# Norm squares added in pairs on GpSimd, and another order of attention's units

### What is the reference?

```python
def _rmsnorm(x, g):
    x32 = x.astype(jnp.float32)
    y = x32 * lax.rsqrt(jnp.mean(x32 * x32, axis=-1, keepdims=True) + EPS)
    return (y * g.astype(jnp.float32)).astype(x.dtype)
...
    for layer in range(DEPTH):
        if layer == N_A_LAYERS:
            k, v = _shared_kv(x, c, pos, p)
...
        h = _modulate(_rmsnorm(x, p['norm_g'][layer, 0]), sh1, sc1)
        x = x + 0.5 * g1[:, None, :] * _swiglu(h, ...)
        h = _modulate(_rmsnorm(x, p['norm_g'][layer, 1]), sh2, sc2)
        if layer < N_A_LAYERS:
            y, st = _short_conv_mixer(h, ...)
        else:
            q = _rope((h @ p['attn_w_q'][j]).reshape(bt, t, N_HEADS, HEAD_DIM), pos)
            y = _window_attention(q, k, v, pos, k_buf, v_buf, p['attn_sinks'][j]) @ p['attn_w_o'][j]
        x = x + g2[:, None, :] * y
        h = _modulate(_rmsnorm(x, p['norm_g'][layer, 2]), sh3, sc3)
        x = x + 0.5 * g3[:, None, :] * _swiglu(h, ...)
    y = _rmsnorm(x, p['final_norm_g'])
```

### What was edited?

In the norms of the three sub-layers of layer 0 (in the first one for tiles 2 to 4 only) and in the shared key/value norm of tiles 1 to 3, ScalarE squares the odd rows into an F32 buffer, GpSimd squares the even rows into another and adds the two into the BF16 buffer, and TensorE sums four such pairs instead of eight squares. A sum then stands behind the next pair. The first norm's tiles 0 and 1, the other key/value tiles and the norms of layer 1 keep eight sums. In attention, each step lists transposes and values in front of the next scores, and on VectorE the held-back projections are also emptied in front of each `av`.

```diff
@@ def span
+  "sp": 2.2 * w
@@ def squares(nm, t)
+        paired = nm.sub == (0, 0) and t.ti > 1 or nm.sub in ((0, 1), (0, 2)) or nm.sub == "kv" and t.ti in (1, 2, 3)
         out = []
         for j in range(8):
+            if paired and j % 2 == 1:
+                out.append(Unit("sq", t, j, norm=nm))
+                out.append(Unit("sp", t, j, norm=nm))
+                if j > 1:
+                    out.append(Unit("nm", t, j - 2, norm=nm))
+            elif not paired:
+                out.append(Unit("sq", t, j, norm=nm))
+                if j:
+                    out.append(Unit("nm", t, j - 1, norm=nm))
+        out.append(Unit("nm", t, 7, norm=nm))
+        for u in out:
+            u.paired, u.pool = paired, not paired and nm.sub not in ((0, 0), (1, 2), "final") and u.i % 2 == 0
+        return out
@@ def att(s)
-        return [stream[s - lag][stage] for lag, stage in ((-1, 0), (0, 1), (1, 2), (3, 3), (4, 4)) if 0 <= s - lag < len(stream)]
+        return [stream[s - lag][stage] for lag, stage in ((3, 3), (4, 4), (-1, 0), (0, 1), (1, 2)) if 0 <= s - lag < len(stream)]
@@ def behind_maxima(order)
+        if u.kind == "av":
+            out += held
+            held = []
         out.append(u)
         if u.kind == "as":
             out += held
@@ block.tensor, nm
+                    first = u.i == (1 if u.paired else 0)
...
+                    e.matmul(bank("N", 0)[:, :t.n], ONES[:, :], SQ[u.no % 2][:, :t.n], start=first, stop=u.i == 7).then_inc(sq_used, 1)
@@ block.scalar
+                elif kind == "sq" and u.paired:
+                    e.wait_ge(*u.x)
+                    if u.sp:
+                        e.wait_ge(sqp_full, u.sp)
+                    e.activation(out=SF[u.i % 2][:, :t.n], in_=X[:, u.i, t.c0:t.c0 + t.n], func=AF.Square).then_inc(sf_full, 1)
@@ block.gpsimd
+                elif kind == "sp":
+                    e.wait_ge(*u.x)
+                    if u.sp_before:
+                        e.wait_ge(sqp_full, u.sp_before)
+                    xs = X[:, u.i - 1, t.c0:t.c0 + t.n]
+                    e.tensor_tensor(out=SF[0][:, :t.n], in0=xs, in1=xs, op=ALU.mult).then_inc(sf_own, 1)
+                    if u.no >= 2:
+                        e.wait_ge(sq_used, u.no - 1)
+                    e.wait_ge(sf_full, u.sf)
+                    e.wait_ge(sf_own, u.sp)
+                    e.tensor_tensor(out=SQ[u.no % 2][:, :t.n], in0=SF[0][:, :t.n], in1=SF[1][:, :t.n], op=ALU.add).then_inc(sqp_full, 1)
```

More of the change, by code:

```diff
@@ L73, in span @@
     return {"gu": 3.6 * w, "dn": 0.22 * f * w, "cina": 3.6 * w, "cinb": 1.8 * w, "co": 0.45 * w, "kk": 1.8 * w, "vv": 0.9,
-            "qq": 1.8 * w, "oo": 1.8 * w, "sq": 0.6 * w, "rs": 2.6 + 1.2 * w, "hh": 0.95 * w, "hs": 4.0, "yo": 0.75 * w, "ada": 0.5}.get(u.kind, 0.0)
+            "qq": 1.8 * w, "oo": 1.8 * w, "sq": 0.6 * w, "sp": 2.2 * w, "rs": 2.6 + 1.2 * w, "hh": 0.95 * w, "hs": 4.0, "yo": 0.75 * w, "ada": 0.5}.get(u.kind, 0.0)
 def spread(main, side, end=1.0):
@@ L433, in build @@
         PR = [sb("pr%d" % i, [128, 1024], BF16) for i in range(2)]
-        KV = sb("KV", [128, 9220], BF16)
+        KV = sb("KV", [128, 9280], BF16)
         RS = [sb("rs%d" % i, [128, 512], F32) for i in range(2)] + [PR[1][:, :].bitcast(F32)]
@@ L445, in build @@
         ZB = [PR[i][:, :].rearrange("p (c n) -> p c n", c=2) for i in range(2)]
+        SF = [KVF[:, 3616 + 512 * i:4128 + 512 * i] for i in range(2)]
         KO = PR[0][:, 0:512].bitcast(F32).rearrange("p (c n) -> p c n", c=2)
@@ L472, in build @@
         sq_full, sqp_full, sq_used, rs_full = sem("sq_full"), sem("sqp_full"), sem("sq_used"), sem("rs_full")
+        sf_full, sf_own = sem("sf_full"), sem("sf_own")
         tmp_full, h_done, hs_done = sem("tmp_full"), sem("h_done"), sem("hs_done")
@@ L547, in build @@
         z_end, z_no = {}, {}
-        sq_of, n_sq_by = {}, [0, 0]
+        sq_of, n_sq_by, sums_end = {}, [0, 0], []
+        n_sf = n_sp = last_sp = n_nm = 0
         ab_md, mod_md = {}, {}
@@ L616, in build @@
             if u.kind == "sq":
-                if u.i == 0:
-                    sums_no[u.norm.no, ti] = n_sq // 8
+                u.x, u.sp = x_now[ti, u.i], last_sp
+                if u.paired:
+                    n_sf += 1
+                else:
+                    u.no = n_sq
+                    n_sq += 1
+                    n_sq_by[u.pool] += 1
+                    sq_of[u.no] = (sqp_full if u.pool else sq_full, n_sq_by[u.pool])
+            if u.kind == "sp":
+                n_sp += 1
+                u.x, u.sf, u.sp, u.sp_before = x_now[ti, u.i - 1], n_sf, n_sp, last_sp
                 u.no = n_sq
                 n_sq += 1
-                n_sq_by[u.pool] += 1
-                sq_of[u.no] = (sqp_full if u.pool else sq_full, n_sq_by[u.pool])
-                u.x = x_now[ti, u.i]
+                n_sq_by[1] += 1
+                last_sp = n_sq_by[1]
+                sq_of[u.no] = (sqp_full, last_sp)
             if u.kind == "nm":
-                u.N = sums_no[u.norm.no, ti]
-                u.no = 8 * u.N + u.i
+                u.N, u.no = len(sums_end), n_nm
+                n_nm += 1
+                if u.i == 7:
+                    sums_end.append(n_nm)
             if u.kind == "rs":
@@ L817, in _ @@
                 elif kind == "nm":
-                    if u.i == 0 and u.N >= 1:
+                    first = u.i == (1 if u.paired else 0)
+                    if first and u.N >= 1:
                         e.wait_ge(n_read, u.N)
                     e.wait_ge(*sq_of[u.no])
-                    e.matmul(bank("N", 0)[:, :t.n], ONES[:, :], SQ[u.no % 2][:, :t.n], start=u.i == 0, stop=u.i == 7).then_inc(sq_used, 1)
+                    e.matmul(bank("N", 0)[:, :t.n], ONES[:, :], SQ[u.no % 2][:, :t.n], start=first, stop=u.i == 7).then_inc(sq_used, 1)
                 elif kind == "kk":
@@ L957, in _ @@
                 elif kind == "rs":
-                    e.wait_ge(sq_used, 8 * (u.no + 1))
+                    e.wait_ge(sq_used, sums_end[u.no])
                     if u.free:
@@ L1217, in _ @@
                         e.wait_ge(cso_out, 32)
+                    if blk == 10:
+                        e.wait_ge(sqp_full, last_sp)
                     if (t.ti == 4 and u.i == 3) or (t.ti == 0 and u.i == 0):
```

### Where does the old version spend its time?

How to read it: one execution, slowest core, us unless ns; L and a number is a source line. 1 busy time by engine, 2 the same in 40 slices (tenths; PEclk the granted TensorE clock), 3 DMA queues, 4 the chain that set the end, 5 groups by cost and what they waited for, 6 DMA issues and landing times.

```text
span 3087.1 us, 47928 instructions; the slowest of 8 cores (3066.3 to 3087.1 us)
## 1 busy us (share of the span) xinstructions
PE 2750.1 (89%) x15832; PEld 1348.3 (44%) x15832; DVE 1619.1 (52%) x3070; ACT 860.9 (28%) x1699; POOL 428.8 (14%) x502
## 2 busy tenths in 40 slices
PE   2899999979996999999867999999678779999986
PEld 1344554434443455454423444454344434444443
DVE  2345444567885444444554555445666745464445
ACT  3411111242124311111344111114577654111123
POOL 1100000110001000000121100000677620000000
PEclk9789999989998999999988999999899989999998
DMA  9333312223422444132200536422200022122202
GB/s 192 92 50 60 55 23 47 42 35 57 74 42 54 74 70 69 31 60 35 42 14 7 96 57 101 67 47 35 53 3 15 9 34 42 21 42 42 42 14 103
DMA packets 39245, 158.06 MB, mean 51 GB/s; under 512 B 3616, under 2 KB 7328, under 8 KB 29344
## 3 DMA queue, kind: packets, MB, share of 16 engines
q0 software_dynamic: 24336, 127.12, 24.9%
q1 hardware_dynamic: 14672, 27.88, 3.1%
HBM read 272.52 MB, written 13.51 MB: 93 GB/s over the span
## 4 chain that ended last, share of the span: by engine, by line
PE 72%; DVE 8%; issue 7%; ACT 5%; POOL 4%; DMA 3%; DVEq 1%; ACTq 0%; POOLq 0%; SPq 0%
PE bk L752 48%; PE bk L787 19%; DVE TMPA L1079 2%; DVE X L1010 2%; PE bk L821 2%; DMA ring<-wffn 1%; PE bk L804 1%; POOL TMPA L1301 1%; ACT Hb L968 1%; ACT sq L956 1%; ACT adar L979 1%; POOL ab L1319 1%; DMA adar<-wada 1%; DVE TMPA L1211 1%; PE bk L887 1%
## 5 line engine op out<-in xcount | busy, mean ns | idle before, releaser
L752 PE MATMUL bk<-Hb,ring 128*128 128x512 bf16 (+2 forms) x8720 | 1805.6, 360 | 43.3 <-DVE TMPA L1211 14.0
L752 PEld LDWEIGHTS bk<-Hb,ring 128*128 128x128 bf16 x8720 | 825.2, 99 | 920.6 <-issue 146.0
L787 PE MATMUL bk<-ab,ring 128*128 128x512 bf16 (+2 forms) x3520 | 767.5, 358 | 32.1 <-DVE X L1010 16.7
L1109 DVE TENSOR_TENSOR ab<-sg,bk 128x512 bf16<-128x512 f32 (+2 forms) x440 | 273.4, 621 | 985.5 <-PE bk L752 872.4
L942 ACT ACTIVATE sg<-bk 128x512 f32<-128x512 f32 (+2 forms) x440 | 238.5, 542 | 1524.2 <-PE bk L752 1519.7
L1010 DVE SCALAR_TENSOR_TENSOR X<-bk,Gb,X 128x512 f32<-128x512 f32 x768 | 566.8, 749 | 127.9 <-PE bk L787 80.8
L787 PEld LDWEIGHTS bk<-ab,ring 128*128 128x128 bf16 x3520 | 327.8, 99 | 380.5 <-issue 81.5
L821 PE MATMUL bk<-sq,ONES 128*128 128x512 bf16 (+2 forms) x280 | 104.1, 408 | 162.8 <-ACT sq L956 127.7
L968 ACT ACTIVATE Hb<-TMPA,MODALL,Ab 128x512 bf16<-128x512 f32 (+1 forms) x256 | 188.0, 769 | 215.3 <-DVE TMPA L1079 208.4
L1286 POOL DMA_DIRECT2D adar<-wada x72 | 38.5, 535 | 1038.6 <-PE bk L752 780.0
L1079 DVE TENSOR_TENSOR TMPA<-X,rs 128x512 f32<-128x512 f32 (+1 forms) x240 | 162.7, 706 | 30.4 <-POOL ab L1319 14.1
(11 more groups left out here) (113 smaller groups left out, 1216.0 us busy)
## 6 DMA issues: line engine op xcount, KB each, us to landing
ring<-wffn POOLq DMA_DIRECT2D x60, 1024.0 KB, 16.2
adar<-wada POOLq DMA_DIRECT2D x74, 512.0 KB, 5.9
X<-xin SPq DMA_DIRECT2D x4, 2048.0 KB, 15.5
ring<-wconv POOLq DMA_DIRECT2D x8, 1024.0 KB, 12.7
y<-X SPq DMA_DIRECT2D x8, 1024.0 KB, 4.2
ring<-wffn POOLq DMA_DIRECT2D x12, 512.0 KB, 9.9
ring<-wada POOLq DMA_DIRECT2D x6, 512.0 KB, 16.7
adar<-rope SPq DMA_DIRECT2D x4, 512.0 KB, 4.1
```

The source lines that it names most:

```text
L752: ins = e.matmul(out, w(kk), mv(kk), start=kk == 0, stop=kk == 7)
L787: ins = e.matmul(b[:, :t.n], Wd[:, f, u.i * 128:(u.i + 1) * 128], AB[u.ab % 2][:, f, :t.n], start=f == 0, stop=f == F - 1)
L1109: e.tensor_tensor(out=AB[u.ab % 2][:, u.i, :t.n], in0=SG[u.sg % 2][:, :t.n], in1=bank("U", u.U)[:, :t.n], op=ALU.mult).then_inc(u_read, 1)
```

### What were the times without the change?

| | |
|---|---|
| time, median of three runs | 3074.25 us (3072.79 to 3075.64) |
| the profiled execution's own time | 3088.66 us |
| its span, slowest core | 3087.1 us |
| TensorE matmul busy | 2750.1 us, 89% |
| VectorE busy | 1619.1 us, 52% |
| ScalarE busy | 860.9 us, 28% |
| GpSimd busy | 428.8 us, 14% |
| chain of waits that ended last | TensorE 72%, VectorE 8%, issue 7%, ScalarE 5%, GpSimd 4% |

### What happened to the run time?

New time over old: 1.0166, so slower.

| | before | after |
|---|---|---|
| time, median | 3074.94 us | 3127.68 us (3115.83 to 3129.35) |
| ratio, 95% interval | | 1.0166 (1.0134 to 1.0197) |
| the profiled execution's own time | 3088.66 us | 3115.83 us |
| its span, slowest core (3) | 3087.1 us | 3114.3 us |
| its span on core 0 | 3068.2 us, clock 0.957 | 3109.5 us, clock 0.949 |

A forecast was written before the change was run, and what follows sets the result against it. TensorE was taken to set the pace outside the norm handovers, at about 0.22 us per matmul, idling in handovers and attention. Terms: 14 + 15 - 6 + 5 = 28 us off, about 3046 us, between 3018 and 3077.

The forecast's parts named there:

- 64 sum matmuls fewer, 14 us off: In 16 norm passes over a tile, sum matmuls are halved, 64 fewer at 0.22 us each: 14 us off.
- A sum stands a pair behind its square, so a third of the wait for ScalarE goes, 15 us off: From 560 to 1060 us, sums wait 46.4 us, 43.2 for ScalarE squares; about a third goes, 15 us off.
- GpSimd's second pass, 6 us back: In paired norms, GpSimd gives two passes per pair, about 8 us more per tile, tight in short steps: 6 us back.
- Attention, 5 us off: In attention, projections emptied in order free banks sooner, but maxima behind values make exponentials later: net 5 us off.
- The other side: Squares wait for additions, stalling TensorE 2 us in 16 passes; late maxima hold 70 score steps 0.3 us: 3085 us, slower 0.14.

The follow-up runs named there:

- pairing, short span for GpSimd's work: The pairing without attention's new order, a pair's GpSimd work entered as 0.6 instead of 2.2 when side work is spread over matmuls: 3132.83 us, ratio 1.0191.

### Why was the prediction wrong?

The forecast was 3046 us, 28 us faster, from four terms. The kernel came out 51 us slower. The main cause is that GpSimd's second pass over every pair of rows paces the sums that TensorE waits for in order: with the pairing alone the kernel takes 3107.85 us (ratio 1.0102), with the pairing and only one GpSimd pass per pair 3078.87 us (1.0010). That is 29 of the 31 us that the pairing costs. The second cause is attention's order on VectorE: the new order of attention alone gives a ratio of 1.0032, 10 us, and with the maxima put first again on VectorE 0.9993.

The two parts, timed apart, come to 1.34%. The profiled execution of the kernel after, 3115.83 us, is longer than the kernel before by about as much. Its three other executions took 3126 to 3129 us: in each, two or three of the cores needed 3123 to 3128 us at a granted clock of 0.939 to 0.943, the others 3105 to 3118. No trace of these was kept, so what the other 0.3% is stays open.

Where the pairing's time goes is seen in the four stretches of the trace in which a norm is handed on: the first norm, feed-forward to convolution, convolution to feed-forward, and the shared key/value norm. Summed over the four, on core 1, in us:

| kernel | length | TensorE busy | idle in front of sums | idle in front of other matmuls |
|---|---|---|---|---|
| before | 839.3 | 691.7 | 93.2 | 54.4 |
| pairing alone | 872.9 | 698.4 | 108.8 | 65.7 |
| pairing, one GpSimd pass | 840.0 | 683.9 | 90.4 | 65.8 |
| pairing, short span for GpSimd's work | 897.1 | 700.9 | 138.7 | 57.5 |

The second pass costs TensorE 18 us of waiting in front of sums, and 15 us because the same matmuls take longer: in the last three stretches the granted clock is 0.89, 0.88 and 0.86, with one pass 0.91, 0.92 and 0.89. It adds nothing to the waits in front of other matmuls. Without it the pairing would still not pay: TensorE is 8 us less busy than before and waits 3 us less for sums, but 11 us more in front of other matmuls, a cost that the forecast did not have. Most of that 11 us comes with the longer span by which the side work is spread; the short span takes 8 us of it back and loses 30 in front of the sums.

- *64 sum matmuls fewer, 14 us off.* Half right. Issuing 64 such matmuls twice in the kernel before costs 7 us (0.13% to 0.33%), and in the table TensorE is 8 us less busy with one pass than before.
- *A sum stands a pair behind its square, so a third of the wait for ScalarE goes, 15 us off.* This step failed: next to nothing went. Over the ten passes around the convolution the sums waited 46.2 us before, 55.9 with the pairing alone and 44.5 with one GpSimd pass (core 1). Over the four stretches, most of the wait is in seven waits of over 5 us, and these sum to 57 us before, 55 with the pairing and 53 with one pass. The square that ends such a wait is late by much more than a pair: it stands behind a row of modulations (in one pass of the kernel after, five of them, 3.88 us) or a convolution tap in ScalarE's queue, and the first sum then waited 8.87 us, as single sums did before (8.51 us). A longer distance in TensorE's list does not reorder ScalarE's.
- *GpSimd's second pass, 6 us back.* This is the term that decided, mis-sized nearly fivefold: 29 us. The forecast asked whether 8 us of GpSimd work fits into a step. It does, on average; but the work comes in a burst behind the late first square, one pair every 2.6 us (1.26 us addition, 1.04 us square, and the hops from engine to engine). Behind the first sum TensorE then finds the next ones about 2 us late: over the four stretches, with the pairing alone, there are fourteen waits of 1.5 to 2.5 us, 29 us together, where the kernel before has one and the pairing with one pass three (core 1). The engine's share of busy time (16%) says nothing of that.
- *Attention, 5 us off.* The sign was wrong. The gain that was named came: with the new order alone, projections waited 12 us for emptied banks in attention on core 1, instead of 25. So did the loss that was named beside it, and it took the gain back: exponentials waited 54 us for the maxima instead of 25, and scores 30 instead of 16 us for the exponentials. What VectorE does ahead of the maxima had become what waits: emptying projections, in front of each emptying of values, it waited 56 us for TensorE instead of 27 (for values 29 instead of 42). In sum TensorE's waits in attention grew little, by 0 us on core 1 and 3 us on core 3; its matmuls took 8 and 6 us longer, at a granted clock of 0.89 instead of 0.90. Why the clock was lower there the runs do not show.
- *The other side.* The forecast's way to a slower kernel was that ScalarE's squares wait for GpSimd's additions, that gates and modulations behind them stall TensorE by 2 us in each of 16 passes, and that late maxima hold up 70 score steps by 0.3 us. It was put at 3085 us with a chance of 0.14. Its own terms, 32 and 21 us less 14 for the matmuls, come to 39 us over 3074, about 3113 us; the sum was wrong, and the stated range ended at 3077, below either. Squares did wait for additions, 40 us in ten passes, but they had waited 34 us for sums before, and this did not reach TensorE through gates and modulations: its waits in front of matmuls other than sums are the same with one pass and with two, and smaller with the short span, where squares waited longest (45 us). What reached it were the late sums. The late maxima came, with 14 us more in front of the scores instead of 21. The chance was far too low.

The waits also cost through the clock. On core 0 the mean granted clock fell from 0.957 to 0.949 over the span. In the windows around the wait of 8.87 us, kernel after, core 0 (columns: start and end, length, busy us of TensorE, weight loads, VectorE, ScalarE and GpSimd, granted clock, DMA share, GB/s):

```profile
984.00:993.30 9.30, 0.47 (x3) 0.00 (x0) 5.84 (x10) 6.57 (x11) 1.26 (x1) 0.71 0.71 119
993.30:999.00 5.70, 5.57 (x22) 3.27 (x23) 1.17 (x2) 2.16 (x4) 5.08 (x5) 0.57 0.54 155
```

TensorE was idle, and its clock was mostly at the lower of its two levels when work came back: 16 matmuls of 258 columns took 3.65 us right behind the wait, and 1.92 us in the same kernel 12 us earlier. The Trainium skill, page "TensorE: Matmul & The Clock Gate", section "HAM oscillation — how this bites in real kernels", describes this for waits on DMA: an engine that falls idle between bursts starts each burst at half rate. The trace agrees for a wait on another engine, with those 3.65 against 1.92 us. So fewer matmuls bought little: in the stretch of the shared key/value norm on core 3, with 12 sum matmuls fewer, TensorE's busy time was 196.04 us after and 194.95 us before, at a mean granted clock of 0.86 instead of 0.89.

### What carries over to other kernels?

Before work is taken from a busy engine and given to an idle one, write down the period at which the idle one delivers, all its passes and hops in a row, and compare it with the pace at which the busy engine asks within the burst, not with the length of a whole step. A longer distance between producer and consumer helps only if the producer's own queue is not what holds it back. When an eviction is moved ahead of a reduction on the same in-order engine, follow the loop that starts with the reduction: here 13 us less of waiting for banks were bought with 14 us more of waiting for exponentials, and the kernel lost 10 us. When work is spread out to make room for a slower producer, price the matmuls behind the places that move: here they waited 11 us more.

### What did the runs show of the hardware?

- A wait of 8.87 us on TensorE was paid twice: at a granted clock of 0.57 the 16 matmuls behind it took 3.65 us, where 16 of the same shape had taken 1.92 us 12 us earlier.
- Over the four stretches around the norms the same 3515 matmuls kept TensorE busy for 698.4 us with both GpSimd passes and for 683.9 us with one, where it waited 18 us less.
- GpSimd took 1.04 us to multiply a 128x512 F32 tile with itself into F32, 1.26 us to add two such tiles into BF16, and 1.09 us for that addition with one operand taken straight from the residual tile.
